# Second layer's input projection: four column groups at once, by quarters of the inner dimension

## The chip, the cores and the metric

The kernel runs on one core of a Trainium2 chip, as one launch. The metric is the device time of one execution in microseconds (us). Five engines work side by side, each on its own queue in order: TensorE (PE) multiplies and transposes into PSUM, ScalarE (ACT) and VectorE (DVE) copy and compute, GpSimd (POOL) does rotary embeddings and some transfers, and SyncE (SP) issues nearly all DMA transfers. They wait for each other by semaphores that the code sets by hand.

## The reference

Two layers over a sequence of 256 positions of width 2048, in float32. All weights are read once from memory.

```python
def hybrid_layer(x, ...):
    h = rmsnorm(x, pre_g)
    pr = split_columns(einsum('bsd,de->bse', h, w_in))      # 6024 mixer columns + 4 x 2048 gate columns
    ya, yb, yc, yd = four mixers of pr, each times its SiLU gate   # 512 wide each
    gates = sigmoid(pr['gate'].reshape(b, s, 4, 2048))
    merged = sum over b of gates[:, :, b] * (y_b @ w_branch[b])
    out = rmsnorm(merged @ w_out, post_g)
    return x + out
```

## The kernel before, in words

**Precision.** Each float32 operand is split in two float32r parts, hi and lo. A product is three matmuls: hi by hi, hi by lo, lo by hi (lines 1571 to 1573 in `chunk`, 1670 to 1672 in `half_chunk`).

**Chunks.** All weights are read in chunks of two 128-row blocks (`KC = 2`) by 502 columns (mixer columns, `MW`) or 512. A layer has 12 mixer column groups of 8 chunks (`CPG`). A full chunk is 12 matmuls: 2 blocks, 2 halves of the sequence, 3 products. For chunk j, SP loads `raw` into one of four slots (`load`, line 386), ACT rounds it to `w_hi` (`split`, line 599), DVE computes `w_lo` (line 956), PE multiplies. ACT may write slot j once PE has done chunk j - 4; SP may load j once `lo` of chunk j - 4 is done. Each engine's order is the order of its code.

**Left operand.** `lhs` holds x transposed, as 16 blocks of 128 by 256, hi and lo. Steps `hT0` to `hT7` stand for two blocks each, that is for one chunk's inner dimension. For layer two, x is first made by `stream(n)` (step `xn1` to `xn3`, line 1085: residual of quarter n, 512 columns, two instructions), then PE transposes it (`turn_input(n)`, eight 128 by 128 transposes for a quarter, line 1587), ACT makes the hi part out of PSUM (`input_hi`, line 666) and DVE the lo part (`input_lo`, line 1106).

**The start of layer two.** `SEAM` lists what chunks 0 to 15 are: column groups 0 and 1, the first two inner chunks of both first, then the other six of group 0, then of group 1. Chunks 0 to 3 are run for the first half of the sequence ahead of the second. In between, PE transposes quarter 1 after the second half of chunk 1, quarter 2 ahead of chunk 5 and quarter 3 ahead of chunk 7. Groups 2 and 3 follow with their eight chunks each. DVE's `last_group` (line 1099) empties PSUM banks 6 and 7, which still hold the last output group of layer one; quarter 3 is transposed into these. ACT's `squares` (line 672) and DVE's `norm` (lines 1119 to 1123) make the row scale `rn` that every drain of a group applies.

**Blocks and moves.** For other transposes the kernel has a second way: DVE transposes 32 by 32 blocks in place of rows (`blocks_turned`, line 1012), and 16 DMAs put the blocks where they belong. `move(dst, src, i, moved)` issues two of them (line 330); `moves(l, j)`, called in `load` after the wait for the slot and ahead of the load of chunk j, issues `move` 0 to 7 ahead of eight successive loads. In the kernel before no two such series overlap.

Of the kernel before, what the change touches and what calls it, by code (L numbers as in the profile page):

```python
# [40 lines left out]
for _name, _w in (("a_u", 512), ("a_v", 512), ("a_z", 512), ("b_cq", 512), ("b_ckv", 256), ("b_kr", 64),  # L41
# [7 lines left out]
KC = 2  # L49
NW = 512  # L50
# [25 lines left out]
PAIRS = 2  # L76
SEAM = [(g, c) for g in range(2) for c in range(2)] + [(g, c) for g in range(2) for c in range(2, CPG)]

# [14 lines left out]
HEADS = [f"hT{b}" for b in range(8)]  # L93
PE_ALL = [PE_STEPS + ["hA"], HEADS + PE_STEPS]
ACT_ALL = [HEADS[1:] + ACT_STEPS + ["hA0", "hA1"] + ACT_LAST, HEADS + ACT_STEPS + ACT_LAST]
DVE_ALL = [HEADS[1:] + DVE_STEPS + ["hA0", "hA1"],
           ["hT0", "hT1", "xn1", "hT2", "hT3", "xn2", "hT4", "hT5", "xn3", "hT6", "hT7"] + DVE_STEPS]
POOL_ALL = [["mask"] + POOL_STEPS, POOL_STEPS]
# [18 lines left out]
def trunk(nc, x, x_t, w_in, a_ln_g, a_w_t, b_q_norm_g, b_kv_norm_g, b_w_uq, b_w_ukv,  # L117
          c_ik_norm_g, d_sinks, w_branch, w_out, post_norm_g, tables, masks, out):
    with ExitStack() as ctx:
# [64 lines left out]
        m2_moved = sem("m2_moved")  # L184
        p0_moved = sem("p0_moved")
        p1_moved = sem("p1_moved")
        n_moved = sem("n_moved")
# [84 lines left out]
        def group_end(l, g):  # L272

            return CPG + 1 if l > 0 and g == 0 else (g + 1) * CPG - 1

        def turn_bank(b):

            return 4 + b % 2 if b < 6 else b

# [31 lines left out]
        m1_blocks, m1_turned = in_rows(proj[:, 1, 1024:2048]), in_rows(proj[:, 0, 3072:4096])  # L311
        m2_blocks, m2_turned = in_rows(proj[:, 1, 2048:3072]), in_rows(proj[:, 0, 4096:5120])
        p0_blocks, p0_turned = in_rows(proj[:, 1, 0:1024]), in_rows(probT[:, 0:1024])
        p1_blocks, p1_turned = in_rows(proj[:, 1, 0:2048]), in_rows(probT)
# [6 lines left out]
        def _(sp):  # L321
# [10 lines left out]
            def moves(l, j):  # L332
# [69 lines left out]
            for l in range(DEPTH):  # L402
                def mix_groups(g0, n, j0):
                    for g in range(n):
                        for c in range(CPG):
                            if l > 0 and g0 == 0 and g < 2:
# [58 lines left out]
        def _(pool):  # L465
# [32 lines left out]
            for l in range(DEPTH):  # L498
# [92 lines left out]
        def _(act):  # L591
# [13 lines left out]
            def drain(l, q, dst, seen, scale=1.0):  # L605

                act.wait_ge(mm_done, l * CHUNKS + seen + 1 + SLOTS)
                act.activation(dst, bank((q % 2) * 2, 0, dst.shape[-1]), ACT.Copy, scale=scale).then_inc(act_drained, 1)

# [50 lines left out]
            for l in range(DEPTH):  # L660
                def input_hi(b, c=0):
# [5 lines left out]
                    last.then_inc(*act_s.did(f"hT{b}"))  # L667

                def squares(part, c):

# [43 lines left out]
                for g in range(1, 5):  # L714
                    j = g * CPG
                    if l == 0 and g == 1:
# [6 lines left out]
                        splits(l, j + 5, j + 6)  # L723
                    elif g == 1:
                        splits(l, j + 2, j + 6)
                    else:
                        splits(l, j, j + 4)
# [208 lines left out]
        def _(dve):  # L936
# [26 lines left out]
            def drain(l, q, dst, seen, scale=1.0):  # L963

                dve.wait_ge(mm_done, l * CHUNKS + seen + 1 + SLOTS)
                dve.tensor_scalar(dst, bank((q % 2) * 2 + 1, 0, dst.shape[-1]), scale, None, ALU.mult).then_inc(dve_drained, 1)

# [124 lines left out]
            for l in range(DEPTH):  # L1092
# [8 lines left out]
                def input_lo(b, c=0):  # L1101
# [7 lines left out]
                    last.then_inc(*dve_s.did(f"hT{b}"))  # L1109

                def xT_lo(k):

# [57 lines left out]
                for g in range(1, 5):  # L1170
                    j = g * CPG
                    if l > 0 and g == 1:
                        splits(l, j + 2, j + 6)
                    else:
                        splits(l, j, j + 4)
                    if l == 0 and g == 1:
# [383 lines left out]
        def _(pe):  # L1560
# [98 lines left out]
            for l in range(DEPTH):  # L1659


                def half_chunk(j, t):
# [3 lines left out]
                    wh, wl = (wslot(w, slot_of(l, j), (KC, MW)) for w in (w_hi, w_lo))  # L1666
                    o = bank(2 * g + t, 0, MW)
                    for k in range(KC):
# [6 lines left out]
                def turn_input(n):  # L1675
# [3 lines left out]
                    for t in range(1 if n == 0 else 0, TT):  # L1679
                        for b in (2 * n, 2 * n + 1):  # L1680
                            if n == 0:
                                pe.wait_ge(head_ready, (l - 1) * 3 + b + 2)
                            elif n < 3 and t == 0:
                                seen(dve_s, f"hT{b - 2}")
                            for i in range(2):
# [5 lines left out]
                if l > 0:  # L1691
# [6 lines left out]
                    for j in range(4):  # L1698
                        if j < 2:
                            seen(dve_s, f"hT{j}")  # L1700
                        half_chunk(j, 1).then_inc(mm_done, 1)
                        if j == 1:
                            turn_input(1)
                    for j in range(4, 2 * CPG):
                        g, c = SEAM[j]
                        if j in (5, 7):
                            turn_input((j - 1) // 2)
                        if g == 0:
                            seen(dve_s, f"hT{c}")
                        chunk(l, j, j, lhs, KC * c, KC, MW, 2 * g, False, c == CPG - 1)  # L1710
                for c in range(CPG if l == 0 else 0):
# [22 lines left out]
                    chunk(l, c, c, lhs, KC * c, KC, MW, 0, c == 0, c == CPG - 1)  # L1734
                for g in range(1 if l == 0 else 2, 5):
                    pair_free(l, g - 2)
                    chunks(l, g * CPG, lhs, MW, 2 * (g % 2), 0, CPG)
                for g in range(5, 9):
                    j = g * CPG
                    b0 = 2 * (g % 2)  # L1740
                    if g == 7:
# [8 lines left out]
                        mm.then_inc(*pe_s.did("A2"))  # L1750
                    pair_free(l, g - 2)
                    chunks(l, j, lhs, MW, b0, 0, CPG)
# [237 lines left out]
```

## Time and profile before

| | |
|---|---|
| median of 3 runs | 1664.13 us (1664.1 to 1664.16) |
| profiled execution, its own time | 1665.31 us |
| its span, first to last instruction | 1663.5 us |
| mean granted TensorE clock | 0.999 |
| PE busy | 99% |
| DVE, ACT, POOL busy | 63%, 47%, 11% |
| DMA | 341.45 MB, mean 205 GB/s |

The span lies 1.81 us below the time of its own execution, and that execution lies 1.18 us above the median. A PE that is busy 99% of the span leaves some 11 us in which it runs nothing, most of it at the two ends.

### The profile page before, as it was taken

How to read it: one execution, taken by the hardware profiler on the slowest of the kernel's cores; microseconds unless marked ns; L12 is line 12 of the kernel's file. 1: busy time of each engine (PE TensorE's matmuls, PEld its weight loads, DVE VectorE, ACT ScalarE, POOL GpSimd, SP SyncE). 2: the span in 40 equal slices, each digit the busy share in tenths (PEclk: the TensorE clock that was granted, in tenths of full speed). 3: DMA queues.
4: the chain of work that ended last, by engine and by line, in shares of the span. 5: the costliest groups of instructions: out<-in, count | busy, mean ns of one | idle time of the engine just before them, and what ended most of it. 6: DMA issues, size and time to landing. Idle time of an engine off the chain costs nothing.

```text
span 1663.5 us, 20160 instructions
## 1 busy us (share of the span) xinstructions
PE 1652.7 (99%) x7676; PEld 1375.4 (83%) x7676; DVE 1052.8 (63%) x1324; ACT 775.8 (47%) x991; POOL 184.2 (11%) x223
## 2 busy tenths in 40 slices
PE   9999999999999999999999999999999999999997
PEld 7888888888888888888888888888888888888886
DVE  6458657777566555565574595676775665555654
ACT  7444444444444444445454544444454454444543
POOL 1000118520000000000010001294200000000000
PEclk9999999999999999999999999999999999999999
DMA  9765875876967867776586659668669677668663
GB/s 340 218 192 169 210 219 157 209 204 182 231 172 199 233 211 231 216 210 201 176 260 192 195 163 229 202 166 217 175 197 239 172 215 211 213 215 237 191 211 131
DMA packets 313889, 341.45 MB, mean 205 GB/s; under 512 B 156672, under 2 KB 207104, under 8 KB 313536
## 3 DMA queue, kind: packets, MB, share of 16 engines
q1 hardware_dynamic: 311776, 333.38, 69.9%
q0 software_dynamic: 1728, 6.50, 1.4%
q8 instruction: 60, 0.98, 0.2%
q14 instruction: 37, 0.30, 0.1%
q10 hardware_dynamic: 288, 0.28, 0.1%
HBM read 318.07 MB, written 4.19 MB: 194 GB/s over the span
## 4 chain that ended last, share of the span: by engine, by line
PE 99%; DMA 1%; DVE 0%; ACT 0%; DVEq 0%; SPq 0%; issue 0%
PE ps L1571 31%; PE ps L1572 31%; PE ps L1573 31%; PE ps L1615 1%; DMA raw<-in_w_in_dram 1%; PE ps L1638 1%; PE ps L1587 1%; PE ps L1932 0%; PE ps L1930 0%; PE ps L1931 0%; PE ps L1832 0%; PE ps L1651 0%; PE ps L1768 0%; PE ps L1767 0%; PE ps L1766 0%; PE ps L1670 0%
## 5 line engine op out<-in xcount | busy, mean ns | idle before, releaser
L956 DVE TENSOR_TENSOR w_lo<-raw,w_hi 128x1024 fp32r<-128x1024 f32 (+1 forms) x573 | 712.6, 1254 | 542.5 <-ACT w_hi L599 540.6
L599 ACT ACTIVATE w_hi<-raw 128x1024 fp32r<-128x1024 f32 (+1 forms) x583 | 612.7, 1056 | 781.8 <-PE ps L1573 658.4
L1571 PE MATMUL ps<-w_hi,lhs 128*128 128x512 f32 (+1 forms) x1988 | 774.2, 389 | 0.7 <-DVE w_lo L956 0.7
L1572 PE MATMUL ps<-w_lo,lhs 128*128 128x512 f32 (+1 forms) x1988 | 770.9, 388 | 0.0
L1573 PE MATMUL ps<-w_hi,lhs 128*128 128x512 f32 (+1 forms) x1988 | 770.8, 388 | 0.0
L1571 PEld LDWEIGHTS ps<-w_hi,lhs 128*128 128x128 f32 x1988 | 373.1, 188 | 78.6 <-issue 3.6
L1573 PEld LDWEIGHTS ps<-w_hi,lhs 128*128 128x128 f32 x1988 | 373.1, 188 | 75.4
L1572 PEld LDWEIGHTS ps<-w_lo,lhs 128*128 128x128 f32 x1988 | 373.2, 188 | 74.0
L1571 PE MATMUL ps<-w_hi,yT 128*128 128x512 f32 (+1 forms) x280 | 107.2, 383 | 0.0
L1572 PE MATMUL ps<-w_lo,yT 128*128 128x512 f32 (+1 forms) x280 | 107.2, 383 | 0.0
L1573 PE MATMUL ps<-w_hi,yT 128*128 128x512 f32 (+1 forms) x280 | 107.2, 383 | 0.0
L483 POOL TENSOR_TENSOR tmp<-proj,tabs 128x512 f32<-128x512 f32 (+2 forms) x28 | 28.5, 1018 | 336.8 <-DVE proj L1255 266.8
L1573 PEld LDWEIGHTS ps<-w_hi,yT 128*128 128x128 f32 x280 | 52.6, 188 | 10.3
L1571 PEld LDWEIGHTS ps<-w_hi,yT 128*128 128x128 f32 x280 | 52.6, 188 | 10.2
L1572 PEld LDWEIGHTS ps<-w_lo,yT 128*128 128x128 f32 x280 | 52.6, 188 | 10.2
L587 POOL DMA_DIRECT2D proj<-in_post_norm_g_dram x2 | 1.2, 577 | 422.6 <-DVE yT L1460 422.6
L813 ACT ACTIVATE gate<-ps,rn_half 128x512 f32<-128x512 f32 x60 | 37.5, 677 | 0.0
L583 POOL TENSOR_TENSOR w_lo<-raw,w_hi 128x1024 fp32r<-128x1024 f32 x10 | 24.0, 2399 | 120.2 <-ACT w_hi L599 101.6
L1387 DVE SCALAR_TENSOR_TENSOR gate<-gate,ps 128x512 f32<-128x512 f32 x48 | 30.7, 681 | 1.8 <-PE ps L1573 1.8
L638 ACT ACTIVATE area<-ps,nmx 128x128 f32<-128x128 f32 (+2 forms) x64 | 25.1, 416 | 11.8 <-DVE nmx L1329 11.8
L507 POOL DMA_DIRECT2D out_dram<-wide x4 | 2.9, 725 | 249.0 <-DVE wide L1085 249.0
L1391 DVE TENSOR_TENSOR wide<-wide,gate 128x1024 f32<-128x1024 f32 x24 | 29.4, 1226 | 0.8
(198 smaller groups left out, 862.1 us busy)
## 6 DMA issues: line engine op xcount, KB each, us to landing
raw<-in_w_in_dram SPq DMA_DIRECT2D x256, 512.0 KB, 4.8
raw<-in_w_in_dram SPq DMA_DIRECT2D x191, 502.0 KB, 4.5
raw<-in_w_branch_dram SPq DMA_DIRECT2D x64, 512.0 KB, 4.4
raw<-in_w_out_dram SPq DMA_DIRECT2D x64, 512.0 KB, 4.6
raw<-in_b_w_uq_dram SPq DMA_DIRECT2D x6, 512.0 KB, 5.7
proj<-proj SPq DMA_DIRECT2D x96, 32.0 KB, 3.5
wide<-in_x_dram SPq DMA_DIRECT2D x4, 512.0 KB, 7.2
raw<-in_b_w_ukv_dram SPq DMA_DIRECT2D x4, 512.0 KB, 4.8
```

Source lines behind the costliest of these rows:

```text
L483: pool.tensor_tensor(a, src, c4, ALU.mult)
L583: pool.tensor_tensor(wslot(w_lo, s, n), wslot(raw, s, n), wslot(w_hi, s, n).bitcast(F32), ALU.subtract).then_inc(pool_lo, 1)
L599: act.activation(wslot(w_hi, s, n), wslot(raw, s, n), ACT.Copy).then_inc(hi_done, 1)
L638: last = act.activation(prob[:, at + h * width + first:at + (h + 1) * width], bank(b, a + first, width - first), ACT.Exp, bias=nmx[:, t, h ...
L813: last = act.activation(gate[:, t], bank(t), ACT.Tanh, scale=rn_half[:, t:t + 1])
L956: dve.tensor_tensor(wslot(w_lo, s, n), wslot(raw, s, n), wslot(w_hi, s, n).bitcast(F32), ALU.subtract).then_inc(lo_done, 1)
L1387: last = dve.scalar_tensor_tensor(out=dst, in0=gate[:, t], scalar=1.0, in1=bank(2 + t), op0=ALU.add, op1=ALU.mult)
L1391: last = dve.tensor_tensor(cols, cols, gate[:], ALU.add)
L1571: pe.matmul(o, hi, wh[:, k], start=a, stop=False)
L1572: pe.matmul(o, hi, wl[:, k], start=False, stop=False)
L1573: mm = pe.matmul(o, lo, wh[:, k], start=False, stop=z)
L1587: return pe.transpose(ps[0:n, b, col:col + P], src, ident)
```

## The change

In layer two, groups 0 to 3 are computed together: for each quarter of the inner dimension (four of `hT`'s steps two by two) all four groups take their two chunks. They use all eight PSUM banks (group 2 banks 6 and 7, group 3 banks 4 and 5). Quarters 2 and 3 of x (the third and fourth) are no longer transposed by PE: DVE makes blocks (`input_blocks`) and SP moves them with 32 DMAs, issued ahead of the loads of chunks 10 to 17 and 14 to 21. ACT and DVE then make hi and lo from SBUF (`moved_input_hi`, `moved_input_lo`). The drains of the four groups stand at chunks 28 to 35. The chunks' number and sizes stay.

```diff
-SEAM = [(g, c) for g in range(2) for c in range(2)] + [(g, c) for g in range(2) for c in range(2, CPG)]
+SEAM = [(g, 2 * u + c) for u in range(4) for g in range(4) for c in range(2)]
...
+            return 3 * CPG + 2 * g + 1 if l > 0 and g < 4 else (g + 1) * CPG - 1
...
+        def group_bank(l, g):
+
+            return {2: 6, 3: 4}[g] if l > 0 and g in (2, 3) else 2 * (g % 2)
...
+        x_blocks, x_turned = [m0_blocks, m1_blocks], [m0_turned, m1_turned]
...
+                for u, at in ((0, 10), (1, 14)):
+                    if l > 0 and at <= j < at + 8:
+                        sp.wait_ge(dve_s.sem, dve_s.at(l, f"xb{2 + u}"))
+                        move(x_turned[u], x_blocks[u], j - at, x_moved[u])
...
-                    pool.wait_ge(pe_s.sem, pe_s.at(l, "hT7"))
...
+                def moved_input_hi(u):
+
+                    act.wait_ge(x_moved[u], 256)
+                    for b in (4 + 2 * u, 5 + 2 * u):
+                        for i in range(2):
+                            k = 2 * b + i
+                            last = act.activation(lhs[:, 0, k], x_turned[u][:, b % 2, i * SEQ:(i + 1) * SEQ], ACT.Copy, scale=gcol(l, k))
+                        last.then_inc(*act_s.did(f"hT{b}"))
...
-                    splits(l, 4, 5)
+                    splits(l, 4, 6)
                     input_hi(2)
                     input_hi(3)
-                    splits(l, 5, 8)
-                    input_hi(4)
-                    input_hi(5)
-                    splits(l, 8, 9)
+                    splits(l, 6, 9)
                     act.wait_ge(dve_s.sem, dve_s.at(l, "xn2"))
                     squares(0, slice(0, 3 * NW))
-                    splits(l, 9, 10)
-                    input_hi(6)
-                    input_hi(7)
+                    splits(l, 9, 11)
                     act.wait_ge(dve_s.sem, dve_s.at(l, "xn3"))
                     squares(1, slice(3 * NW, D_MODEL)).then_inc(*act_s.did("ss"))
+                    splits(l, 11, 18)
+                    moved_input_hi(0)
+                    splits(l, 18, 24)
+                    moved_input_hi(1)
+                    splits(l, 24, 28)
+                    act.wait_ge(dve_s.sem, dve_s.at(l, "rn"))
+                    for g in range(4):
+                        splits(l, 28 + 2 * g, 30 + 2 * g)
+                        drain(l, g, proj[:, 0, g * MW:(g + 1) * MW], group_end(l, g), rn[:, 0:1])
+                    splits(l, 36, 40)
...
+                def input_blocks(n):
+
+                    dve.wait_ge(dve_s.sem, dve_s.at(l, f"xn{n}"))
+                    blocks_turned(x_blocks[n - 2], wide[:, :, n * NW:(n + 1) * NW]).then_inc(*dve_s.did(f"xb{n}"))
...
                     input_lo(0, P)
                     input_lo(1, P)
+                    last_group(0)
+                    last_group(1).then_inc(dve_drained, 1)
                     stream(1)
-                    splits(l, 4, 5)
+                    splits(l, 4, 6)
                     input_lo(2)
                     input_lo(3)
+                    splits(l, 6, 7)
                     stream(2)
-                    splits(l, 5, 7)
-                    last_group(0)
-                    last_group(1).then_inc(dve_drained, 1)
+                    input_blocks(2)
+                    splits(l, 7, 8)
                     dve.wait_ge(dve_drained, l * DRAINS + PAIRS)
-                    input_lo(4)
-                    input_lo(5)
                     stream(3)
-                    splits(l, 7, 9)
-                    input_lo(6)
-                    input_lo(7)
-                    splits(l, 9, 10)
+                    splits(l, 8, 9)
+                    input_blocks(3)
+                    splits(l, 9, 12)
                     norm()
+                    splits(l, 12, 18)
+                    moved_input_lo(0)
+                    splits(l, 18, 24)
+                    moved_input_lo(1)
+                    splits(l, 24, 28)
...
-                        if j == 1:
+                        if j == 2:
                             turn_input(1)
-                    for j in range(4, 2 * CPG):
+                    for j in range(4, 4 * CPG):
                         g, c = SEAM[j]
-                        if j in (5, 7):
-                            turn_input((j - 1) // 2)
+                        if j == 4:
+                            pe.wait_ge(dve_drained, l * DRAINS + PAIRS)
+                        if j == 6:
+                            seen(dve_s, "hT3")
                         if g == 0:
                             seen(dve_s, f"hT{c}")
-                        chunk(l, j, j, lhs, KC * c, KC, MW, 2 * g, False, c == CPG - 1)
+                        chunk(l, j, j, lhs, KC * c, KC, MW, group_bank(l, g), c == 0, c == CPG - 1)
...
-                for g in range(1 if l == 0 else 2, 5):
-                    pair_free(l, g - 2)
+                for g in range(1 if l == 0 else 4, 5):
+                    pair_free(l, g - 2 if l == 0 else 0)
```

## Rows read from the trace of the kernel before

**Rows 1.** The page, busy time of the engines.
```profile
PE 1652.7 (99%) x7676; PEld 1375.4 (83%) x7676; DVE 1052.8 (63%) x1324; ACT 775.8 (47%) x991; POOL 184.2 (11%) x223
```
**Rows 2.** Waits of PE: engine line waited for: us in total, times, longest.
```profile
PE ps L1571 <- DVE w_lo L956: 0.7, 1, 0.7
```
**Rows 3.** Timeline of PE, start of layer two: start, us, line.
```profile
838.25 1.03 PE L1587 MATMUL ps<-tabs,wide 128*128 128x128 f32 x8
...
841.82 0.38 PE L1571 MATMUL ps<-w_hi,lhs 128*128 128x502 f32 x1
...
844.27 0.39 PE L1573 MATMUL ps<-w_hi,lhs 128*128 128x502 f32 x1
844.50 1.04 PE L1587 MATMUL ps<-tabs,wide 128*128 128x128 f32 x8
845.29 0.47 PE L1571 MATMUL ps<-w_hi,lhs 128*128 128x502 f32 x1
845.60 0.39 PE L1572 MATMUL ps<-w_lo,lhs 128*128 128x502 f32 x1
```
**Rows 4.** Timeline of DVE, same stretch.
```profile
835.84 1.41 DVE L1085 SCALAR_TENSOR_TENSOR wide<-wide,rs,area 128x512 f32<-128x512 f32 x2
...
839.98 1.66 DVE L1106 SCALAR_TENSOR_TENSOR lhs<-ps,gcols,lhs 128x256 fp32r<-128x256 f32 x4 [0.52 <-ACT lhs L666]
...
842.88 2.31 DVE L956 TENSOR_TENSOR w_lo<-raw,w_hi 128x1004 fp32r<-128x1004 f32 x2
845.11 1.28 DVE L1099 TENSOR_TENSOR wide<-ps,proj 128x512 f32<-128x512 f32 x2
...
855.15 0.15 DVE L1119 TENSOR_REDUCE ms<-ss 128x2 f32<-128x4 f32 x1
...
857.78 0.21 DVE L1123 COPY rn<-rs 128x2 f32<-128x2 f32 x1
```
**Rows 5.** Lines of DVE, shapes apart: times, busy us, mean ns.
```profile
L1012 DVE STREAM_TRANSPOSE proj<-wide 128x512 f32<-128x512 f32 x12 | 7.8, 690 | 0.2
```
**Rows 6.** Timeline of ACT, same stretch.
```profile
839.11 1.57 ACT L666 ACTIVATE lhs<-ps,gcols 128x256 fp32r<-128x256 f32 x4 [0.89 <-PE ps L1587]
...
847.72 1.50 ACT L672 ACTIVATE area<-wide 128x1536 f32<-128x1536 f32 x1
...
853.03 0.65 ACT L672 ACTIVATE area<-wide 128x512 f32<-128x512 f32 x1
...
870.63 1.04 ACT L599 ACTIVATE w_hi<-raw 128x1004 fp32r<-128x1004 f32 x1 [1.64 <-PE ps L1573]
```
**Rows 7.** Timeline of SP's queue, late in layer two, loads with moves.
```profile
1496.96 1.99 SPq L330 DMA_DIRECT2D proj<-proj  x2
...
1519.66 1.25 SPq L330 DMA_DIRECT2D proj<-proj  x2
1520.96 0.60 SPq L386 DMA_DIRECT2D raw<-in_w_branch_dram  x1
1521.66 1.24 SPq L330 DMA_DIRECT2D proj<-proj  x2
```
**Rows 8.** DMA issues, 1520 to 1530 us: count, KB each, median us to landing.
```profile
raw<-in_w_in_dram SPq DMA_DIRECT2D x3, 512.0 KB, 5.3
```
**Rows 9.** Tile raw, 820 to 900 us, landing of its loads.
```profile
DMA to landing us min/median/max: 3.7/4.5/6.8
```
**Rows 10.** Stretches: length, PE, PEld, DVE, ACT, POOL busy (count), PEclk, DMA share, GB/s.
```profile
10.00:14.00 4.00, 4.00 (x19) 3.16 (x18) 2.43 (x6) 3.11 (x6) 0.00 (x0) 1.00 1.04 396
1120.00:1130.00 10.00, 10.00 (x46) 8.28 (x45) 6.58 (x5) 5.07 (x5) 9.69 (x12) 1.00 0.94 228
1656.00:1658.00 2.00, 0.00 (x0) 0.00 (x0) 1.90 (x7) 0.00 (x0) 0.00 (x0) 1.00 0.01 4
1660.00:1664.00 4.00, 0.00 (x0) 0.00 (x0) 0.00 (x0) 0.00 (x0) 0.00 (x0) 0.50 0.35 112
```
**Rows 11.** Timeline of PE, its first ten matmuls.
```profile
1.19 4.45 PE L1658 MATMUL ps<-sel 128*128 128x512 bf16 x10 [1.19 <-DVE sel L1089]
```

More of the change, by code:

```diff
@@ L93 @@
 HEADS = [f"hT{b}" for b in range(8)]
-PE_ALL = [PE_STEPS + ["hA"], HEADS + PE_STEPS]
-ACT_ALL = [HEADS[1:] + ACT_STEPS + ["hA0", "hA1"] + ACT_LAST, HEADS + ACT_STEPS + ACT_LAST]
+PE_ALL = [PE_STEPS + ["hA"], HEADS[:4] + PE_STEPS]
+ACT_ALL = [HEADS[1:] + ACT_STEPS + ["hA0", "hA1"] + ACT_LAST, HEADS[:4] + ["ss"] + HEADS[4:] + ACT_STEPS[1:] + ACT_LAST]
 DVE_ALL = [HEADS[1:] + DVE_STEPS + ["hA0", "hA1"],
-           ["hT0", "hT1", "xn1", "hT2", "hT3", "xn2", "hT4", "hT5", "xn3", "hT6", "hT7"] + DVE_STEPS]
+           ["hT0", "hT1", "xn1", "hT2", "hT3", "xn2", "xb2", "xn3", "xb3", "rn"] + HEADS[4:] + DVE_STEPS[1:]]
 POOL_ALL = [["mask"] + POOL_STEPS, POOL_STEPS]
@@ L185, in trunk @@
         p0_moved = sem("p0_moved")
+        x_moved = [sem(f"x_moved{u}") for u in (2, 3)]
         p1_moved = sem("p1_moved")
@@ L272, in group_end @@
         def group_end(l, g):
-            return CPG + 1 if l > 0 and g == 0 else (g + 1) * CPG - 1
+            return 3 * CPG + 2 * g + 1 if l > 0 and g < 4 else (g + 1) * CPG - 1
         def turn_bank(b):
-            return 4 + b % 2 if b < 6 else b
+            return 4 + b % 2
+        def group_bank(l, g):
+            return {2: 6, 3: 4}[g] if l > 0 and g in (2, 3) else 2 * (g % 2)
         def slot_of(l, j):
@@ L405, in mix_groups @@
                         for c in range(CPG):
-                            if l > 0 and g0 == 0 and g < 2:
+                            if l > 0 and g0 == 0 and g < 4:
                                 gg, cc = SEAM[c + g * CPG]
@@ L607, in drain @@
                 act.wait_ge(mm_done, l * CHUNKS + seen + 1 + SLOTS)
-                act.activation(dst, bank((q % 2) * 2, 0, dst.shape[-1]), ACT.Copy, scale=scale).then_inc(act_drained, 1)
+                act.activation(dst, bank(group_bank(l, q), 0, dst.shape[-1]), ACT.Copy, scale=scale).then_inc(act_drained, 1)
             def turned_hi(l, name, b, dst, scale=1.0, last=True):
@@ L699, in _ @@
                     input_hi(1, P)
-                    splits(l, 4, 5)
+                    splits(l, 4, 6)
                     input_hi(2)
                     input_hi(3)
-                    splits(l, 5, 8)
-                    input_hi(4)
-                    input_hi(5)
-                    splits(l, 8, 9)
+                    splits(l, 6, 9)
                     act.wait_ge(dve_s.sem, dve_s.at(l, "xn2"))
                     squares(0, slice(0, 3 * NW))
-                    splits(l, 9, 10)
-                    input_hi(6)
-                    input_hi(7)
+                    splits(l, 9, 11)
                     act.wait_ge(dve_s.sem, dve_s.at(l, "xn3"))
                     squares(1, slice(3 * NW, D_MODEL)).then_inc(*act_s.did("ss"))
-                for g in range(1, 5):
+                    splits(l, 11, 18)
[8 more added lines that the diff above has]
+                    splits(l, 36, 40)
+                for g in range(1, 5 if l == 0 else 1):
                     j = g * CPG
@@ L723, in _ @@
                         splits(l, j + 5, j + 6)
-                    elif g == 1:
-                        splits(l, j + 2, j + 6)
                     else:
@@ L965, in drain @@
                 dve.wait_ge(mm_done, l * CHUNKS + seen + 1 + SLOTS)
-                dve.tensor_scalar(dst, bank((q % 2) * 2 + 1, 0, dst.shape[-1]), scale, None, ALU.mult).then_inc(dve_drained, 1)
+                dve.tensor_scalar(dst, bank(group_bank(l, q) + 1, 0, dst.shape[-1]), scale, None, ALU.mult).then_inc(dve_drained, 1)
             def rsqrt(n):
@@ L1109, in input_lo, with moved_input_lo @@
                     last.then_inc(*dve_s.did(f"hT{b}"))
+                def moved_input_lo(u):
+                    for b in (4 + 2 * u, 5 + 2 * u):
+                        dve.wait_ge(act_s.sem, act_s.at(l, f"hT{b}"))
+                        for i in range(2):
+                            k = 2 * b + i
+                            last = dve.scalar_tensor_tensor(out=lhs[:, 1, k], in0=x_turned[u][:, b % 2, i * SEQ:(i + 1) * SEQ],
+                                                            scalar=gcol(l, k), in1=lhs[:, 0, k].bitcast(F32),
+                                                            op0=ALU.mult, op1=ALU.subtract)
+                        last.then_inc(*dve_s.did(f"hT{b}"))
+                def input_blocks(n):
+                    dve.wait_ge(dve_s.sem, dve_s.at(l, f"xn{n}"))
+                    blocks_turned(x_blocks[n - 2], wide[:, :, n * NW:(n + 1) * NW]).then_inc(*dve_s.did(f"xb{n}"))
                 def xT_lo(k):
@@ L1152, in _ @@
                     input_lo(1, P)
+                    last_group(0)
+                    last_group(1).then_inc(dve_drained, 1)
                     stream(1)
-                    splits(l, 4, 5)
+                    splits(l, 4, 6)
                     input_lo(2)
                     input_lo(3)
+                    splits(l, 6, 7)
                     stream(2)
-                    splits(l, 5, 7)
-                    last_group(0)
-                    last_group(1).then_inc(dve_drained, 1)
+                    input_blocks(2)
+                    splits(l, 7, 8)
                     dve.wait_ge(dve_drained, l * DRAINS + PAIRS)
-                    input_lo(4)
-                    input_lo(5)
                     stream(3)
-                    splits(l, 7, 9)
-                    input_lo(6)
-                    input_lo(7)
-                    splits(l, 9, 10)
+                    splits(l, 8, 9)
+                    input_blocks(3)
+                    splits(l, 9, 12)
                     norm()
-                for g in range(1, 5):
+                    splits(l, 12, 18)
[3 more added lines that the diff above has]
+                    splits(l, 24, 28)
+                    dve.wait_ge(dve_s.sem, dve_s.at(l, "rn"))
+                    for g in range(4):
+                        splits(l, 28 + 2 * g, 30 + 2 * g)
+                        drain(l, g, proj[:, 1, g * MW:(g + 1) * MW], group_end(l, g), rn[:, 1:2])
+                    splits(l, 36, 40)
+                for g in range(1, 5 if l == 0 else 1):
                     j = g * CPG
[L1172 to L1175, printed above, removed]
+                    splits(l, j, j + 4)
                     if l == 0 and g == 1:
@@ L1666, in half_chunk @@
                     wh, wl = (wslot(w, slot_of(l, j), (KC, MW)) for w in (w_hi, w_lo))
-                    o = bank(2 * g + t, 0, MW)
+                    o = bank(group_bank(l, g) + t, 0, MW)
                     for k in range(KC):
@@ L1682, in turn_input @@
                                 pe.wait_ge(head_ready, (l - 1) * 3 + b + 2)
-                            elif n < 3 and t == 0:
-                                seen(dve_s, f"hT{b - 2}")
                             for i in range(2):
@@ L1750, in _ @@
                         mm.then_inc(*pe_s.did("A2"))
-                    pair_free(l, g - 2)
+                    pair_free(l, 1 if l > 0 and g == 5 else g - 2)
                     chunks(l, j, lhs, MW, b0, 0, CPG)
```

## The prediction

> **What bounds the kernel now.** I read the page's first part, then PE's waits, then the timelines of PE, DVE, ACT and SP around the start of layer two, then the DMA's landings. TensorE is busy 1652.7 us of the span [rows 1], and the only wait of its matmuls on weights or operands in the whole span is 0.7 us, at the head [rows 2]. So at the start of layer two PE stands still for nobody. Time can be gained there only by taking instructions from PE; everything that the change moves to other engines is free while it is in time, and costs its lateness where it is not. DVE and ACT are busy 63% and 47% [rows 1], so it is their order and their latencies, and SP's queue, that have to be followed, not their sums.
>
> **What is removed.** PE gives up two series of eight transposes. In the timeline a matmul starts at 844.27, the transposes at 844.50, and the next two matmuls at 845.29 and 845.60 [rows 3]. Twelve matmuls start from 841.82 to 844.27 [rows 3], 0.223 us apart. Without the series the second matmul after it would start at 844.27 + 2 x 0.223 = 844.72, so one series costs 0.88 us and two cost 1.76 us. That is the whole possible gain, 0.11% of the time. (A difference of 0.2%, 3.33 us, is about the least that I count as a change of this kernel.) The series of quarter 1 stays and only changes place with half a chunk of 6 x 0.223 = 1.34 us.
>
> **What holds up to chunk 10.** I keep before's clock. The quarter 1 series starts at 838.25 + 1.34 = 839.59. It needs `xn1`: DVE's `stream(1)` began at 835.84 and takes 1.41, and now `last_group` (1.28) is ahead of it [rows 4], so `xn1` is there at 838.53, 1.06 in time. `dve_drained`, for which PE now waits at chunk 4 (841.82), comes at 837.1. Queued behind either wait are PE's matmuls, so both would cost one for one; neither binds. ACT's hi parts start 0.86 after the series (838.25 to 839.11) and take 1.57 [rows 3, 6]: 840.45 to 842.02. DVE's lo parts follow 0.87 later and take 1.66 [rows 4, 6], so `hT3` is done at 842.98; PE asks for it at chunk 6, 841.82 + 2 x 2.68 = 847.18 (a chunk is 12 matmuls, 2.68).
>
> **What is added on DVE and SP.** After `hT3` DVE does split 6 (hi by 843.06 with 1.04 each [rows 6], lo 1.15 later [rows 4], 844.25), `stream(2)` (845.66) and two block transposes of 690 ns [rows 5], which is 847.04: `xb2`. SP waits for it ahead of load 10; behind that wait stand all further loads. Now 32 moves go through SP. Late in layer two a pair of moves takes 1.25 of SP, its load 0.60, and the next pair begins 2.00 after the first [rows 7]. So loads 10 to 13 leave 2.00 apart, the first at 847.04 + 1.30 = 848.34, and SP is ready for chunk 14 at 855.04. Ahead of loads 14 to 17 both series stand, four moves each: 3.30 a load, more than PE's 2.68 a chunk. This overlap the trace of before does not have.
>
> How long a load takes to land is the unknown. From the nearest rows: 5.3 us where pairs of moves are issued between loads [rows 8]; at this place without moves 4.5, and 3.7 to 6.8 at the extremes [rows 9]. I take 5.3, since it has the same mixture of transfers. Then load 10 lands at 853.64, hi 10 is done at 854.68 and lo 10 at 855.9. SP must see lo 10 before it starts on chunk 14, so it starts there at 855.9; loads 14, 15, 16 and 17 leave at 858.5, 861.8, 865.1 and 868.4. Their other gate is `lo` four chunks back. DVE's `norm` (855.15 to 857.99, 2.84 [rows 4]) now stands after split 11: ACT's squares of the last quarter (two of 0.65 [rows 6]) end at 855.9, hi 11 at 856.95, lo 11 at 858.15, `norm` at 861.0, lo 12 at 862.15, just ahead of SP's start on chunk 16 at 862.5 and of PE's chunk 12 at 841.82 + 8 x 2.68 = 863.26.
>
> **The step that ends last.** `moved_input_hi(0)` stands on ACT behind split 17, and `moved_input_lo(0)` on DVE behind it too, so `hT4` waits for load 17, whatever the moves do (the last move of the first series leaves before it). Load 17 lands at 868.4 + 5.3 = 873.7; hi 17 ends at 874.75, lo 17 at 875.95, two lo instructions of 0.415 (1.66 over four) make `hT4` at 876.85. PE asks for `hT4` at chunk 16, 841.82 + 12 x 2.68 = 873.98. PE waits 2.9 us. With 4.5 us to land the same steps give 1.3, with 3.7 they give 0.4, with 6.8 they give 5.9. Chunk 17 needs `hT5`, 0.83 after `hT4`, while chunk 16 runs 2.68: no cost.
>
> **A rule weighed.** Where 48 KB moves in 128-byte pieces run between loads, the DMA engines are 0.94 busy and move 228 GB/s; at the head, with loads of long rows, they are full at 396 GB/s [rows 10]. The Trainium skill, "DMA: Bandwidth & Descriptors", section "Why small descriptors are slow (HBM only)", says in my words that transfers from SBUF to SBUF do not pay for small pieces. By that rule the moves would cost the DMA no more than their bytes, loads would land in 4.5 us, and the sum would be -1.76 + 1.3, 1663.7 us. The row speaks against it here, and I go by the row.
>
> **Cost nothing.** The second moved quarter: its last pair leaves with load 21, which waits for lo 17, so by 882 all has landed, and chunk 24 is at 876.85 + 8 x 2.68 = 898.3. The drains: group 0 ends with chunk 25 and its banks are asked for by group 4 at chunk 32, six chunks or 16 us later; on ACT and DVE they stand among splits which run more than one chunk ahead of PE. ACT's and DVE's hi and lo instructions of quarters 2 and 3 are as many as before. POOL drops its wait for PE and otherwise waits for ACT's squares as before. If the squares came later by 3 us or more, `norm` and split 12 would hold chunk 12; that delay is the same chain, not another one.
>
> **Sum.** Against the profiled execution: 1665.31 - 1.76 + 2.9 = 1666.45. That execution lies 1.18 above the median of the runs shown, so the forecast for the median is 1664.13 - 1.76 + 2.9 = 1665.3 us, slightly slower and no change that counts.
>
> **Rivals.** First, most of the gain stays: load 17 lands by 872.1 and PE waits 1.3 or less, 1662.4 (no wait at all) to 1663.7. For it: at this place loads landed in 4.5 us at the median [rows 9], and DVE may reach `xb2` sooner. Against it: in these rows there were no moves, and SP's 3.30 per load hold whatever the DMA does. The rule of the Trainium skill weighed above ("DMA: Bandwidth & Descriptors") leads to this rival's end of 1663.7.
>
> Second, slower: the DMA fills up between `xb2` and load 17. POOL stores two quarters of x (512 KB each) in the same stretch, behind `xn2` and `xn3`. Where a further 512 KB transfer met moves and loads, a pair of moves took SP 1.99 instead of 1.25 [rows 7]. Four pairs at that price push load 17 by 4 x 0.74 = 3.0, to a wait of 5.9, and a landing of 6.8 alone gives the same: 1664.13 - 1.76 + 5.9 = 1668.3. From a landing of load 17 after 876.0 on, the time is over 1667.5. PE's granted clock can add to it: after the last matmul it still shows 1.00 in 1656 to 1658, and 0.50, that is 1.2 GHz, in 1660 to 1664 [rows 10]. The first ten matmuls of 512 columns took 4.45 us [rows 11], 0.445 each, twice the warm step. As many at that level after the wait would add 4.45 - 2.23 = 2.2 us: 1670.5. The Trainium skill, "TensorE: Matmul & The Clock Gate", section "HAM oscillation — how this bites in real kernels", says that a pause of the engine can make the work after it start at half rate; by it this rival would price at its upper end. The trace agrees as far as the tail goes; no row shows a pause amid matmuls.
>
> Third, the wait sits elsewhere: weights of chunks 12 to 15 come late, since `norm` or the loads hold them. The chain is the same, so the time would be that of the second, from 1665 to 1668.
>
> **How the numbers follow.** Forecast, a wait of 1.3 to 4.6 at chunk 16 or just ahead of it: 0.56, with a range of its own of 1663.7 to 1667.0. Most of the gain: 0.21. Slower by a full DMA, the third among it: 0.23, of which a little stays below 1667.5. Faster by over 0.2% would need more than the 1.76 that there is: 0.02, for what I have not seen. Slower by over 0.2%: 0.21. Within: 0.77. The range holds the first rival to its end and the second up to somewhat above its price without the clock, 1662.3 to 1669.0.
>
> **What would show it.** PE's line 1587 has 16 instructions fewer. PE's waits get one row for `lhs` of DVE at the first matmul of chunk 16, near 874, of 1 to 4 us. SP shows four moves between loads, 3.3 apart, and ACT a wait on the load of chunk 17. I am wrong in the mechanism if PE waits nowhere, if it waits for `w_lo` ahead of chunk 12, or if it waits for the moves themselves; in size if load 17 lands outside 872 to 876.

## The result: 1666.53 us against 1664.14, and the profile after

| | before | after |
|---|---|---|
| median of 22 runs each | 1664.14 us | 1666.53 us |
| lowest to highest | 1663.66 to 1664.86 | 1664.20 to 1668.34 |
| ratio, 95% interval | | 1.0014 [1.0008, 1.0020] |
| profiled execution, span | 1665.31, 1663.5 us | 1665.68, 1663.9 us |

The change costs 2.4 us, and its executions lie 4.1 us apart where those of before lie 1.2 apart. The forecast was 1665.3 in a range of 1662.3 to 1669.0.

PE's busy time and its waits in the profile after, where [rows 1] and [rows 2] answer (`chunk` is now lines 1614 to 1616):

```profile
PE 1650.8 (99%) x7660; PEld 1372.7 (82%) x7660; DVE 1055.6 (63%) x1328; ACT 776.4 (47%) x991; POOL 183.5 (11%) x223
```
```profile
PE ps L1614 <- DVE lhs L1138: 2.4, 1, 2.4
PE ps L1614 <- DVE w_lo L977: 1.6, 2, 0.9
```

The 16 transposes are gone (7676 matmuls to 7660). A wait for `lhs` is new: line 1138 is `moved_input_lo`. Of the 1.6 us for `w_lo`, 0.70 are the wait at the head that before has too, and 0.86 are new. The timeline of PE shows where both new waits are:

```profile
867.72 0.38 PE L1616 MATMUL ps<-w_hi,lhs 128*128 128x502 f32 x1
868.96 0.49 PE L1614 MATMUL ps<-w_hi,lhs 128*128 128x502 f32 x1 [0.86 <-DVE w_lo L977]
869.29 0.39 PE L1615 MATMUL ps<-w_lo,lhs 128*128 128x502 f32 x1
...
874.20 0.39 PE L1616 MATMUL ps<-w_hi,lhs 128*128 128x502 f32 x1
876.96 0.50 PE L1614 MATMUL ps<-w_hi,lhs 128*128 128x502 f32 x1 [2.37 <-DVE lhs L1138]
```

868.96 is the start of chunk 14, 876.96 that of chunk 16. What a stop costs is the gap between starts less the usual 0.223, plus what the first matmul after it takes longer (0.33 to the next start): 1.24 - 0.22 + 0.11 = 1.12 us, and 2.76 - 0.22 + 0.12 = 2.65 us, 3.77 together. Less the 1.76 of the transposes that is +2.0.

SP's queue in the same stretch (line 336 is a move, 396 a load), and ACT and DVE at the end of the chain:

```profile
846.24 1.39 SPq L336 DMA_DIRECT2D proj<-proj  x2
...
855.54 2.55 SPq L336 DMA_DIRECT2D proj<-proj  x4
858.13 0.60 SPq L396 DMA_DIRECT2D raw<-in_w_in_dram  x1
858.83 3.03 SPq L336 DMA_DIRECT2D proj<-proj  x4
861.90 0.77 SPq L396 DMA_DIRECT2D raw<-in_w_in_dram  x1
862.77 3.50 SPq L336 DMA_DIRECT2D proj<-proj  x4
866.31 0.60 SPq L396 DMA_DIRECT2D raw<-in_w_in_dram  x1
867.01 2.55 SPq L336 DMA_DIRECT2D proj<-proj  x4
869.60 0.60 SPq L396 DMA_DIRECT2D raw<-in_w_in_dram  x1
```
```profile
866.62 1.05 ACT L608 ACTIVATE w_hi<-raw 128x1004 fp32r<-128x1004 f32 x1 [5.48 <-DMA raw<-in_w_in_dram]
...
873.83 1.04 ACT L608 ACTIVATE w_hi<-raw 128x1004 fp32r<-128x1004 f32 x1 [1.66 <-DMA raw<-in_w_in_dram]
874.78 1.69 ACT L684 ACTIVATE lhs<-proj,gcols 128x256 fp32r<-128x256 f32 x4
```
```profile
876.03 1.67 DVE L1138 SCALAR_TENSOR_TENSOR lhs<-proj,gcols,lhs 128x256 fp32r<-128x256 f32 x4
```

Four moves stand ahead of each of loads 14 to 17. ACT waits 5.48 us for load 14, which left at 858.13 and is used from 866.62, some 8.5 us later; and again for load 17 (869.60 to 873.83), behind which the hi and lo parts of `hT4` follow at once (874.78, 876.03). In these stretches the DMA has nothing left. The columns are those of [rows 10], the first two rows are of before and the last two of after:

```profile
855.00:860.00 5.00, 5.00 (x24) 4.21 (x23) 4.66 (x18) 2.41 (x3) 3.87 (x7) 1.00 0.94 264
860.00:865.00 5.00, 5.00 (x24) 4.19 (x23) 3.13 (x4) 2.22 (x3) 0.00 (x0) 1.00 1.01 340
...
855.00:860.00 5.00, 5.00 (x24) 4.21 (x23) 2.69 (x11) 2.09 (x2) 3.87 (x7) 1.00 1.08 292
860.00:865.00 5.00, 5.00 (x24) 4.22 (x23) 3.08 (x8) 1.05 (x1) 0.00 (x0) 1.00 1.09 258
```

Before's DMA is about as busy there (POOL's parameter loads run in both kernels), but it moves more: a full DMA by itself did not stop PE.

### The profile page after: what moved, and what is told of

Same layout as the page of the kernel before. It is cut to its first block, busy times and chain, and to the rows that moved or that the text cites. A ratio compares the mean times of both kernels' runs of the same rounds, so it can differ in the third digit from the quotient of the medians.

```text
span 1663.9 us, 20167 instructions
## 1 busy us (share of the span) xinstructions
PE 1650.8 (99%) x7660; PEld 1372.7 (82%) x7660; DVE 1055.6 (63%) x1328; ACT 776.4 (47%) x991; POOL 183.5 (11%) x223
## 4 chain that ended last, share of the span: by engine, by line
PE 96%; DMA 1%; DVE 1%; SPq 1%; ACT 0%; issue 0%; DVEq 0%
PE ps L1614 30%; PE ps L1615 30%; PE ps L1616 30%; DMA raw<-in_w_in_dram 1%; PE ps L1658 1%; PE ps L1681 1%; SPq L336 0%; PE ps L1630 0%; PE ps L1975 0%; PE ps L1974 0%; PE ps L1973 0%; DVE w_lo L977 0%; PE ps L1875 0%; PE ps L1694 0%; PE ps L1811 0%; PE ps L1810 0%
## 5 line engine op out<-in xcount | busy, mean ns | idle before, releaser
L494 POOL TENSOR_TENSOR tmp<-proj,tabs 128x256 f32<-128x256 f32 (+2 forms) x28 | 31.1, 1111 | 0.0
```

What stands on the lines that cost most here:

```text
L494: pool.tensor_tensor(b[:, :, 0], src[:, :, 1], s3, ALU.mult)
```

## The experiments

The theory was that four moves a load hold loads 14 to 17, through SP's issue time and the DMA together, and that `hT4` hangs on load 17. The rivals: the new order costs by itself; POOL's parameter loads (seven, 0.87 MB, issued from 855.6 to 859.5) are the cause; SP alone; the small pieces alone. Medians are of 11 runs, of the last one 8; before stood at 1664.21 beside e1 to e4, 1664.25 beside e5 to e8, 1664.07 beside e9 to e11 and 1664.06 beside e12.

| | median us | against before, 95% interval |
|---|---|---|
| e1_apart | 1662.93 | 0.9993 [0.9984, 1.0001] |
| e2_params_late | 1665.60 | 1.0008 [1.0000, 1.0017] |
| e3_moves_on_pool | 1666.29 | 1.0014 [1.0005, 1.0023] |
| e4_long_pieces | 1665.51 | 1.0007 [0.9999, 1.0016] |
| e5_before_pause | 1667.12 | 1.0018 [1.0010, 1.0027] |
| e6_fewer_turns | 1663.34 | 0.9994 [0.9986, 1.0003] |
| e7_hT4_early | 1662.92 | 0.9998 [0.9988, 1.0008] |
| e8_apart_late | 1662.28 | 0.9988 [0.9979, 0.9997] |
| e9_near_miss | 1663.98 | 0.9999 [0.9990, 1.0007] |
| e10_near_miss_2 | 1663.73 | 0.9998 [0.9989, 1.0007] |
| e11_all_three | 1661.69 | 0.9985 [0.9977, 0.9994] |
| e12_longer_pause | 1668.64 | 1.0027 [1.0016, 1.0037] |

**e1_apart: no load has four moves ahead of it**

```diff
-                for u, at in ((0, 10), (1, 14)):
+                for u, at in ((0, 10), (1, 18)):
```

> The second series of moves stands ahead of loads 18 to 25 instead of 14 to 21, so that no load has four moves ahead of it. Theory (SP's queue and the DMA together, four moves a load, hold loads 14 to 17, and hT4 hangs on load 17): loads leave about 2.0 us apart, PE waits 0.5 us or less, time 1662.4 to 1662.9 (1664.13 less 1.76). Rival 'order' (the four-group order and hT4's place behind split 17 cost by themselves): PE still waits some 2.4 us at chunk 16, time about 1666. Rival 'POOL' (its parameter loads of 0.87 MB in the same stretch hold load 14): the wait at chunk 14 stays near 1 us, time about 1663.5.

The median is 1662.93. PE's waits:

```profile
PE ps L1614 <- DVE w_lo L977: 1.1, 2, 0.8
PE ps L1614 <- DVE lhs L1138: 0.2, 1, 0.2
```

The wait for `hT4` falls from 2.4 to 0.2 with nothing else moved, so it came of the overlap of the two series and not of the order: that rival is out. The 0.8 at chunk 14 stays, as the rival 'POOL' had it. Loads 15 to 17 do not land faster, they leave earlier. Their landings, the last column, in the change and then in e1:

```profile
raw<-in_w_in_dram SPq DMA_DIRECT2D x3, 502.0 KB, 4.8
...
raw<-in_w_in_dram SPq DMA_DIRECT2D x3, 502.0 KB, 6.2
```

Load 17 leaves at 865.89 here, at 869.60 in the change. What e1 took away is SP's time. The stop at chunk 14 still costs 1.1 us: in the profiles the changed stage is 0.07 us shorter than before's.

**e2_params_late: POOL's parameter loads after chunk 26**

```diff
+                    pool.wait_ge(mm_done, l * CHUNKS + 26 + SLOTS)
                 pool.dma_start(a_wT[0:64], a_w_t[l, 0:64]).then_inc(aw_loaded, 16)
```

> The changed kernel, but POOL issues the second layer's a_w_t and gain loads only after chunk 26. Rival 'POOL': both waits go or nearly, 1662.5 to 1664.0. Theory: only the landing of load 14 gets shorter; loads 15 to 17 still leave 3.3 us or more apart, PE keeps 1.5 to 3 us of its waits, time 1664.0 to 1665.5.

The median is 1665.60. In its profile chunk 14 no longer waits and chunk 16 does:

```profile
PE ps L1615 <- DVE lhs L1139: 2.0, 1, 2.0
```

So the stop at chunk 14 is POOL's share, and the greater one is not. (Load 14 takes 5.5 us here and 8.5 in the change. The profiles of e4 and e7 below have POOL's loads in place and load 14 takes 7.5 and 7.6, which did not stop PE.) What is left does not come of long landings. Those of loads 15 to 17, and the DMA:

```profile
raw<-in_w_in_dram SPq DMA_DIRECT2D x3, 502.0 KB, 4.3
```
```profile
860.00:865.00 5.00, 5.00 (x24) 4.22 (x23) 3.60 (x8) 1.74 (x2) 0.00 (x0) 1.00 0.87 224
```

The loads land as fast as before's (4.5, [rows 9]). But they leave 3.3 to 3.5 us apart, since four moves take SP 2.55, and PE needs a chunk each 2.68. SP's queue alone is enough for a stop of 2.0 us.

The timeline of PE after the stop holds what I had priced but not put into the forecast:

```profile
875.02 0.66 PE L1615 MATMUL ps<-w_hi,lhs 128*128 128x502 f32 x1 [1.99 <-DVE lhs L1139]
875.47 0.62 PE L1616 MATMUL ps<-w_lo,lhs 128*128 128x502 f32 x1
...
878.72 0.39 PE L1615 MATMUL ps<-w_hi,lhs 128*128 128x502 f32 x1
```
```profile
876.00:878.00 2.00, 2.00 (x7) 1.56 (x6) 0.87 (x1) 0.80 (x1) 0.00 (x0) 0.50 1.01 250
```

Matmuls start 0.42 apart up to 878.4 and 0.22 from 878.72 on. The granted clock stands at 0.50, 1.2 GHz, in 876 to 878. That is eight or nine matmuls at nearly twice the time, 1.6 to 1.8 us on top of the stop.

**e3_moves_on_pool: the second series on POOL's queue**

```diff
-                for u, at in ((0, 10), (1, 14)):
+                for u, at in ((0, 10),):
...
+                    pool.wait_ge(dve_s.sem, dve_s.at(l, "xb3"))
+                    for i in range(8):
...
+                            pool.dma_start(to[:, :, :, a], blocks[:, :, :, b]).then_inc(x_moved[1], 16)
```

> The second series of 16 moves is issued by POOL's own queue after xb3 (ahead of its parameter loads), the first stays on SP. The same pieces go through the same DMA engines in the same stretch or sooner. If SP's issue time is what delays the loads: SP's loads leave 2.0 apart, PE waits 0.5 us or less, 1662.4 to 1663.0. If the DMA engines are what is full: loads 12 to 16 land in 7 us or more, PE waits 2 to 4 us, 1664.5 to 1666.5.

The median is 1666.29, and PE waits at chunk 16 as in the change (of the 1.2 for `w_lo`, 0.68 are at the head and 0.48 at chunk 15):

```profile
PE ps L1621 <- DVE lhs L1145: 2.4, 1, 2.4
...
PE ps L1621 <- DVE w_lo L984: 1.2, 2, 0.7
```

The landings of the loads that SP issued around 855 to 865, the last column:

```profile
raw<-in_w_in_dram SPq DMA_DIRECT2D x4, 502.0 KB, 7.7
```

SP is free of the second series here and issues load 17 at 865.68, yet ACT starts on it at 873.47 (873.83 in the change). So traffic on the DMA engines is enough for the delay too. Which traffic is not separated: POOL's parameter loads stand behind the moves here and leave from 860.17 to 864.05, beside loads 15 to 17.

**e4_long_pieces: the same 32 DMAs in rows of 512 bytes**

```diff
-                        move(x_turned[u], x_blocks[u], j - at, x_moved[u])
+                            sp.dma_start(x_turned[u][32 * b:32 * (b + 1), :, 128 * a:128 * (a + 1)],
+                                         x_blocks[u][32 * a:32 * (a + 1), :, 128 * b:128 * (b + 1)]).then_inc(x_moved[u], 16)
```

> The same 32 DMAs of 32 KB in the same places, but each moves rows of 512 bytes instead of 128 (the blocks are not put where they belong, so two quarters of x are not transposed). If small pieces fill the DMA: loads land in 4.5 to 5 us, pairs of moves take SP 0.8 to 1.25, PE waits 0 to 1.3, 1662.4 to 1663.7. If SP's time per instruction is all that counts: four moves still take 2.5 us a load, load 17 leaves as before, PE waits 2 us or more, 1664.3 or more.

The median is 1665.51, what was expected if SP's time is what counts and not what was expected if the small pieces do: four moves still take 2.5 us (once 3.0). PE waits once in layer two:

```profile
PE ps L1618 <- DVE lhs L1142: 2.2, 1, 2.2
```
```profile
860.00:865.00 5.00, 5.00 (x24) 4.18 (x23) 2.80 (x7) 1.05 (x2) 0.00 (x0) 1.00 1.01 281
```

With pieces four times as long the DMA is as full and moves 281 GB/s in 860 to 865 where the change moved 258. The small pieces are a minor part. By e1 and e2 it is the number of DMAs that SP issues in one stretch; by e3 the traffic on the engines can do it as well.

**e5_before_pause and e12_longer_pause: nothing but a stop, in the kernel before**

```diff
+                    if l > 0 and g == 2:
+                        lo_seen(pe, l, 19)
                     pair_free(l, g - 2)
```

(For e5. e12 puts a DVE memset of 1024 columns ahead of lo 19 besides.)

> The kernel before, where PE at chunk 16 of layer two also waits for the lo part of chunk 19, which ACT and DVE make only after chunk 15: a pause of some 2.4 us amid matmuls and nothing else. Rival 'only the wait': every execution is about 2.4 us longer, 1666.5 to 1666.7, as close together as before's (about 1 us), granted clock 1.00 after the pause. Theory 'the clock falls in some executions after such a pause': some are 1666.5, others up to 1.7 us longer (3.4 us at 0.50, as the profile of e2_params_late shows), spread 1.5 us or more, median 1666.7 to 1668.

> As e5_before_pause, with a memset of 1024 columns on DVE ahead of the lo part of chunk 19, so that the pause of PE at chunk 16 grows from 2.8 us to some 3.5 to 4. Rival 'only the wait': 0.7 to 1.2 us above e5_before_pause's 1667.1, spread about 1 us apart from two or three executions as there. Theory (PE's clock falls to 0.50 in the more executions, the longer the pause): more than the 2 of 11 of e5_before_pause stand 1 us or more above the lowest, median 1668.3 to 1670, and the profile may show 0.50 after the pause.

e5 stops PE for 2.43 us in its profile, at a clock that stays 1.00. Nine of its executions lie between 1666.54 and 1667.32, two at 1668.37 and 1669.32. e12 stops it for 3.44, and all eight lie between 1668.43 and 1668.87: not the wider spread that I had expected, but a narrow one. Its PE timeline and granted clock:

```profile
874.56 0.39 PE L1578 MATMUL ps<-w_hi,lhs 128*128 128x502 f32 x1
878.39 0.50 PE L1576 MATMUL ps<-w_hi,lhs 128*128 128x502 f32 x1 [3.44 <-DVE w_lo L956]
...
879.89 0.62 PE L1576 MATMUL ps<-w_hi,lhs 128*128 128x502 f32 x1
...
883.47 0.39 PE L1576 MATMUL ps<-w_hi,lhs 128*128 128x502 f32 x1
```
```profile
876.00:878.00 2.00, 0.00 (x0) 0.00 (x0) 1.64 (x2) 0.65 (x2) 0.00 (x0) 1.00 0.66 221
...
880.00:882.00 2.00, 2.00 (x7) 1.56 (x6) 0.00 (x0) 0.00 (x0) 0.00 (x0) 0.50 0.58 212
```

The clock falls only after PE runs again, at some 879.8, and eight matmuls take 0.42 each: 8 x 0.20 = 1.6 us. With the stop, 3.83 - 0.22 + 0.12 = 3.73, that is 5.3 us, and between the profiles of before and e12 PE loses 5.36 in this stage. (The medians lie 4.6 apart. Before's profile has a wait of 0.74 at the head that e12's has not, which may be the difference.) So a stop of this size costs its length, and in some executions another 1.6 to 1.8 us. Length alone does not decide it: the clock fell after stops of 1.99 us (e2), 2.19 (e4), 2.41 (e3) and 3.44 (e12), and not after 2.37 (the change) and 2.43 (e5).

**e6_fewer_turns: 12 of the 16 transposes left out of the kernel before**

```diff
-                                last = turn(turn_bank(b), ...)
+                                if n < 2 or (t == 1 and i == 1):
+                                    last = turn(turn_bank(b), ...)
```

> The kernel before with 12 of the 16 PE transposes of quarters 2 and 3 left out, all waits kept (so most of these two quarters of x is not transposed). If a transpose costs PE 0.88/8 = 0.11 us each: 1664.2 - 1.32 = 1662.9. If the transposes are hidden or the waits around them bind: 1664.1.

The median is 1663.34, 0.91 less than before, where 1.32 less was expected. At the first series PE gets its share (the matmul after it starts 0.14 after the transposes begin, where eight took 0.79), at the second 0.51 remains: there PE arrives earlier and needs the lo part of chunk 7, which by DVE's timeline is done only at some 849.9, behind `stream(3)`; the matmul starts at 850.09. The price per transpose holds; part of it turned into a wait.

**e7_hT4_early: `hT4` and `hT5` ahead of split 17**

```diff
-                    splits(l, 11, 18)
+                    splits(l, 11, 17)
                     moved_input_hi(0)
-                    splits(l, 18, 24)
+                    splits(l, 17, 24)
```

(and the same on DVE)

> The changed kernel, but ACT and DVE make hT4 and hT5 ahead of split 17 instead of behind it. Theory (hT4 comes late because it stands behind load 17, not because its own moves do): the wait at chunk 16 falls to 0.2 to 1 us, that at chunk 14 stays, up to 1 us moves to chunk 17; 1664.0 to 1665.5. Rival (the moves themselves land too late): PE still waits 2 us or more at chunk 16, 1666 or more.

The median is 1662.92, better than I expected: nine executions lie between 1662.19 and 1663.63, and in the profile PE does not wait at this place at all. So `hT4` was late for load 17 and not for its own moves. Two executions lie at 1667.98 (the profiled one, of which below) and 1671.89 (it has no profile; its cause is open).

**e8_apart_late and e11_all_three: e1 and e2 together, and e7 with them**

> Second series ahead of loads 18 to 25 and POOL's parameter loads after chunk 26: both. Theory: what e1_apart still waits (1.3 us, most of it for weights of chunks 14 and 15 which land late beside POOL's loads) goes too; PE waits nowhere, 1662.4 to 1662.6, spread as before's. If the 1.3 us have another cause: 1662.9 as e1_apart.

> The changed kernel with the second series ahead of loads 18 to 25, POOL's parameter loads after chunk 26, and hT4 and hT5 ahead of split 17. Theory: PE waits nowhere at this place, 1662.1 to 1662.5, as e8_apart_late or up to 0.4 us better; an execution that meets a near miss would stand 3 us or more above the others. If e8_apart_late's remaining waits have another cause: 1662.3.

1662.28 and 1661.69, 1.97 and 2.38 us less than before. PE's waits in the profile of e8, and of e11:

```profile
...
PE ps L1615 <- DVE lhs L1139: 0.4, 1, 0.4
...
```
```profile
...
PE ps L1615 <- DVE w_lo L978: 0.7, 1, 0.7
```

In e11 none is left in layer two (the 0.7 is at the head). Both beat both kernels, and e11's runs lie 1.3 us apart, about as close as before's. The transposes explain 1.76 of the 2.38. In the profiles that is what the changed stage gives: e11's PE is 0.87 us ahead of before's at 832.85, ahead of the change, and 2.62 ahead at 980.31, behind it, which makes 1.75. The other 0.6 of the medians does not come from this stage; e10, which takes nothing from PE, stood 0.3 below before too.

**e9_near_miss and e10_near_miss_2: weights that come a little late**

A profile of e7 (last section) suggested that a weight load which comes slightly late sets PE on a slower pace. The edit of e9 to the kernel before; e10 puts a short DVE memset ahead of lo 18 besides:

```diff
+                    if l > 0 and g == 2:
+                        lo_seen(pe, l, 18)
                     pair_free(l, g - 2)
```

> The kernel before, where PE at chunk 16 of layer two also waits for the lo part of chunk 18, which by the rows of e5_before_pause (lo 19 lets PE go at 877.98, so lo 18 some 2.68 earlier, 875.30, against 875.16 when the weight load would have started) comes about 0.1 us too late. In the profile of e7_hT4_early a weight load that came 0.09 us late left every following matmul 0.2333 us apart instead of 0.2234 until the matmuls changed shape. Theory (a near miss sets PE on the slower pace): the matmuls from chunk 16 to the next other shape at some 985 us, about 480, cost 9.9 ns more each: up to 4.8 us, 1666 to 1669 in those executions that fall into it. Rival (a wait costs its own length): 1664.3.

> As e9_near_miss, with one short memset on DVE (65 ns in the profile before, 0.07 to 0.17 with its start) ahead of the lo part of chunk 18, so that PE's weights come 0.2 to 0.3 us late. Theory: a real stop, after which PE falls back to 0.2234, so 1664.4 to 1664.7, less than e9_near_miss if that one was slow; or, if the slow pace comes at this lateness too, 1666 to 1669. Rival (a wait costs its own length): 1664.5.

The medians are 1663.98 and 1663.73, nothing lost. In e9's profile the weight load of chunk 16 starts at 874.73 instead of 874.59, 0.14 late, and the pace goes on at 0.2233:

```profile
874.37 0.19 PEld L1573 LDWEIGHTS ps<-w_hi,lhs 128*128 128x128 f32 x1
874.73 0.19 PEld L1571 LDWEIGHTS ps<-w_hi,lhs 128*128 128x128 f32 x1 [0.17 <-DVE w_lo L956]
```

That theory found no support; in both profiles the weight load came 0.14 late (e10 was meant to be later), so other latenesses are untried.

## Why the prediction was right

The steps are given in before's time, in which the end of layer one reads 0.49 us later than in the profile after (the matmul behind the first transposes starts at 826.67 and at 826.18). PE itself reads 0.68 later from 833 on, so the times below are good to 0.2 us.

- **The transposes, 1.76:** right. e11's profile gains 1.75 in this stage, e6 0.91 of 1.32 for the reason given.
- **Up to chunk 10:** `xn1`, `dve_drained` and `hT3` bound nowhere, as forecast. (That before's PE waits 0.7 us only, at the head, passes over its first wait of 1.19 us for `sel`, [rows 11]; nothing here hangs on it.) SP begins the moves at 846.24, 846.73 in before's clock, forecast 847.04.
- **SP and the loads:** loads 14 to 17 were to leave at 858.5, 861.8, 865.1 and 868.4; they left at 858.6, 862.4, 866.8 and 870.1. The pairs that took 1.5 to 1.75 instead of 1.25 were my second rival's mechanism, at less than its price; in e2, without POOL's parameter loads, four moves took 2.55 again, and load 17 left 3.3 behind load 16 as forecast.
- **Landings, 5.3 for each:** this is the term that was mis-sized, and in both directions. Load 14 took about 8.5, beside POOL's parameter loads, which I had left out of the account; load 17 about 4.2. So load 17 landed at 874.3 where 873.7 was forecast, and `hT4` was done at some 877.4 for 876.85. That this came so near is luck: load 17 left 1.7 late and took 1.1 less, and the two errors nearly cancelled.
- **The wait:** 2.9 at chunk 16 was forecast. It was 0.86 at chunk 14 and 2.37 at chunk 16; the first was listed as a third rival on the same chain, and e2 shows its cause. In lost time the two are 3.77, 0.9 more than forecast.
- **The sum:** it holds where the change lies. At the four transposes before the stage and at the sixteen behind it, before and then after:

```profile
833.72 0.60 PE L1587 MATMUL ps<-tabs,wide 128*128 128x128 f32 x4
982.93 1.95 PE L1748 MATMUL ps<-proj,turned 128*128 128x128 f32 x16
...
833.04 0.60 PE L1630 MATMUL ps<-tabs,wide 128*128 128x128 f32 x4
984.29 1.95 PE L1791 MATMUL ps<-proj,turned 128*128 128x128 f32 x16
```

  PE goes from 0.68 ahead to 1.36 behind, 2.04 lost, where 3.77 less 1.76 is 2.0. The spans differ by 0.4 only, since the profiled execution of before is slower elsewhere: 0.68 ahead of this stage and 1.0 behind the last matmul.
- **The clock:** a candidate for the rest. Before's median less 1.76 plus 3.77 is 1666.15; the measured median is 1666.53, and the runs reach 1668.34. The profile after shows 1.00 throughout its stop, those of e2, e3 and e4 a fall, and that of e12 that a stop alone can bring it. That it raises the change's own runs is argued from these, since none of its slower executions was profiled. The rule of the Trainium skill, "TensorE: Matmul & The Clock Gate", section "HAM oscillation — how this bites in real kernels", that work after a pause can start at half rate, agrees with e2, where the matmuls are 0.42 to 0.45 apart from the first one on. In e12 it agrees in part: eight matmuls are 0.42 apart after the stop of 3.44 us, but the first of them only 1.5 us after PE had taken up its work at the full rate.
- **The rule weighed:** I went by the row against "DMA: Bandwidth & Descriptors" of the Trainium skill, section "Why small descriptors are slow (HBM only)". e4 comes nearer to the rule: four times longer pieces took the DMA from 258 to 281 GB/s and PE's wait at chunk 16 from 2.4 to 2.2. So does e2, where loads 15 to 17 landed in 4.3 us at the median with the moves between them. The long landings came of POOL's parameter loads and the moves together. The right lateness came with a reason that was partly wrong.

## What to carry to other kernels

Work taken from the bounding engine pays only if what feeds that engine has room where the work goes: look at the SP queue and the DMA's share in the very 20 us, not over the span. Series of transfers that overlap should be laid end to end before anything else is tried; here one number (14 to 18) took 2.4 us of loss away and left a median 1.3 us below before's, with an interval that just reaches 1. And an operand made from moved data should not stand behind a load that it does not need.

## What the runs showed of the hardware that I had not expected

A stop of the matmuls can cost more than its length, and how much is uneven. By their times, 2 of 11 executions of e5 paid more, at a stop of 2.4 us; all eight of e12 did, to judge by how close they lie to the profiled one, at 3.4 us. In the profiles that show it the granted clock falls after the engine has taken up its work again: with the first matmul in e2, 1 to 1.5 us later in e4, e3 and e12.

PE also has two paces at full clock. In the profile of e7, two stretches of matmuls of 502 columns at a granted clock of 1.00:

```profile
840.00:878.00 38.00, 38.00 (x171) 31.89 (x170) 25.73 (x44) 20.12 (x29) 5.29 (x9) 1.00 0.94 253
...
900.00:980.00 80.00, 80.00 (x345) 65.82 (x344) 50.72 (x65) 38.93 (x39) 0.00 (x0) 1.00 0.62 183
```

345 matmuls in 80 us are 0.232 each, 171 in 38 us 0.222. By the single starts it is 0.2333 against 0.2234, from 878.46 until the matmuls of 256 columns at 1031.4, with sixteen transposes between that do not end it: 153 us at 4.4% more, 6.5 us. Before's own profile has it too, for a moment: its 18 matmuls up to the transposes at 833.72 are 0.2329 apart, where those of the profile after are 0.2229. In e7 it sets in where a weight load starts 0.09 late:

```profile
878.01 0.19 PEld L1616 LDWEIGHTS ps<-w_hi,lhs 128*128 128x128 f32 x1
878.32 0.19 PEld L1614 LDWEIGHTS ps<-w_hi,lhs 128*128 128x128 f32 x1
878.46 0.19 PEld L1615 LDWEIGHTS ps<-w_lo,lhs 128*128 128x128 f32 x1
```

What sets the pace stays open: e9 and e10 were built to bring it about with a late weight load and did not.
